# Order of late loads, splits, table loads and filler products in a kernel of two transformer blocks

## The edit

- Loads of the last part wait until the third pair of gathers has landed (`yg_in2`); the row `gfb` is asked for behind the third of them.
- In `step(6)` ScalarE scales the gathered rows before it makes the splits of the last part's weights; before, the splits came first.
- In the HGRN2 branch ScalarE loads the table with logarithm and exponential once ahead of each chain; splits of later groups are put between the chain's operations; the steps of a head's output (squares, root, high part) are cut apart and partly moved ahead; the hooks of TensorE stand at other places.
- In the last group of the state space mixer one split comes earlier, the last product of the second tile is ahead of the sum of squares, and 20 filler products follow.
- `keep_running` forms products that nobody reads (128 x 256, into a part of `M` that is free): 32 and 12 at the start, 15 in each of the four `pair` calls, 20 behind the state space mixer, 15 ahead of the last part.

```diff
...
                 sp.wait_ge(s("experts_done"), 1)
-                sp.dma_start(gfb[:, :], I["g_final_2"].partition_broadcast(P)).then_inc(s("wr_in"), 16)
+                sp.wait_ge(s("yg_in2"), 32)
                 for n in range(n_moe, len(units)):
                     load_unit(n)
+                    if n == n_moe + 2:
+                        sp.dma_start(gfb[:, :], I["g_final_2"].partition_broadcast(P)).then_inc(s("wr_in"), 16)
             if moe:
...
 
-            def step(r):
+            def step(r, ahead_of=None):
                 ln_table()
...
                             V.send(A(yg[:, t, 0, :], yg[:, t, 0, :], ACT.Copy, scale=gate[:, 0, t:t + 1]), s("gate_steps"))
+                        else:
+                            advance(ahead_of)
                         if t >= 2:
...
 
-            def hg_chain(jp):
+            def hg_chain(jp, g):
 
+                if jp == 0:
+                    ln_table()
                 act.wait_ge(s("hf_f"), jp + 1)
                 V.send(A(fk[:, :, :], fk[:, :, :], ACT.Ln), s("lnf_ready"))
+                if jp:
+                    hg_k3_high(1)
+                    advance(g + 3, groups[g + 3]["subs"][0][0] + 1)
                 act.wait_ge(s("bcum_ready"), jp + 1)
                 V.send(A(fk[:, :, :], bcum[:, :, :], ACT.Exp), s("eb_ready"))
+                if jp:
+                    advance(g + 3)
                 act.wait_ge(s("qd_ready"), jp + 1)
...
 
-            def hg_k3(n):
+            def hg_k3_squares(n):
                 act.wait_ge(s("hg_out"), n + 1)
                 V.send(A(hsq[:, :], M[:, 0, :], ACT.Square), s("osq_ready"))
+
+            def hg_k3_root(n):
+                ln_table()
                 act.wait_ge(s("osum_ready"), n + 1)
                 rsqrt(rstd[:, :], M[:, 1, :], 1.0 / P, s("orstd_ready"))
+
+            def hg_k3_high(n):
                 act.wait_ge(s("on_ready"), n + 1)
...
                         act.wait_ge(s("ssq_ready"), n_ysq // 3 * 3 + j)
-                    if j == 2:
+                    if j == 2 or (j == 0 and G["w"] == "m_w_out"):
                         advance(g + 2)
...
                         ssd_exp(j, 3)
+                        advance(g + 3, groups[g + 3]["subs"][0][0] + 1)
                         ssd_ecs(j)
...
                         advance(g + 2)
-                        hg_k3(1)
+                        hg_k3_squares(1)
                 elif k == "hg_q":
...
                     advance(g + 2)
-                    hg_chain(j)
+                    if j == 1:
+                        hg_k3_root(1)
+                    hg_chain(j, g)
                 elif k == "hg_og":
...
                     V.send(A(sog[:, 2 * j:2 * j + 2, :], banks, ACT.Sigmoid), free)
+                    advance(g + 2)
                     if j == 0:
...
                     else:
-                        advance(g + 2)
-                        hg_k3(0)
+                        hg_k3_squares(0)
+                        hg_k3_root(0)
+                        hg_k3_high(0)
                 elif k == "gate_a":
...
                         advance(g + 2)
-                        hg_k3(2)
+                        hg_k3_squares(2)
+                        hg_k3_root(2)
+                        hg_k3_high(2)
                 elif k == "up_a":
...
                         act.wait_ge(s("mid_ready"), groups[group_no["up_b", j - 1]]["pair"] + 1)
+                    else:
+                        advance(g + 2)
+                        hg_k3_squares(3)
                     act.wait_ge(*done)
...
                     if j == 0:
-                        advance(g + 2)
-                        hg_k3(3)
+                        hg_k3_root(3)
+                        hg_k3_high(3)
                 elif k == "up_b":
...
                         phase[0] = 1
-                        advance(g + 2)
-                        step(6)
+                        step(6, g + 2)
                         continue
...
                            s("bcum_ready") if i else None)
+                if jp:
+                    advance(g + 3, groups[g + 3]["subs"][0][0] + 1)
                 dve.wait_ge(s("eb_ready"), jp + 1)
...
                 V.link(TN(ke[:, :, :], ke[:, :, :], kx[:, :, :], ALU.mult), s("hg_ops_ready"))
+                if jp:
+                    advance(g + 3)
 
...
                         ssd_m(j, 3)
+                        advance(g + 3, groups[g + 3]["subs"][0][0] + 1)
                         ssd_y(j)
...
 
+            def keep_running(o, q, n):
+
+                pe.wait_ge(s("hi_ready"), q + 1)
+                for _ in range(n):
+                    mm(o, w_hi[:, q % 4, 0, 0:P], w_hi[:, q % 4, 0, :], start=True, stop=True)
+
             def ada_sum(u):
...
                 tile_products(g + 1, 4, False)
-                ssd_ynorm(n)
                 tile_products(g + 1, 5, False)
+                ssd_ynorm(n)
+                keep_running(M[:, 0, 256:512], groups[g]["subs"][0][0], 20)
 
...
 
-            HG_HOOKS = {("hg_og", 0): {3: [(0, 0)]}, ("hg_og", 1): {1: [(1, 0)], 3: [(2, 0)]},
-                        ("hg_f", 1): {0: [(3, 0)], 3: [(0, 1)]}, ("hg_q", 1): {1: [(1, 1)], 3: [(2, 1)]},
+            HG_HOOKS = {("hg_og", 1): {0: [(0, 0)], 2: [(1, 0)]},
+                        ("hg_f", 1): {0: [(2, 0)], 1: [(3, 0)], 3: [(0, 1)]}, ("hg_q", 1): {1: [(1, 1)], 3: [(2, 1)]},
                         ("gate_a", 0): {0: [(3, 1)]},
                         ("gate_a", 1): {0: [(0, 2)], 2: [(1, 2)]}, ("up_a", 1): {0: [(2, 2)], 1: [(3, 2)]},
-                        ("gate_b", 0): {1: [(0, 3)], 2: [(1, 3)], 3: [(2, 3)]}, ("up_b", 0): {0: [(3, 3)]}}
+                        ("gate_b", 0): {0: [(0, 3)], 1: [(1, 3)], 2: [(2, 3)], 3: [(3, 3)]}}
 
...
                 pe.wait_ge(*read_out(g))
+                keep_running(M[:, 1, 256:512], groups[g + 1]["subs"][0][0], 15)
 
...
             step(0)
+            keep_running(M[:, 2, 0:256], 0, 32)
             ada_rows()
+            keep_running(M[:, 2, 0:256], 0, 12)
             for g, G in enumerate(groups):
...
                         step(6)
+                        keep_running(M[:, 2, 0:256], groups[g + 1]["subs"][0][0], 15)
             for g, us in ada_at.items():
```

More of the change, by code:

```diff
@@ L2531, in last_state_group @@
                 tile_products(g + 1, 4, False)
+                tile_products(g + 1, 5, False)
                 ssd_ynorm(n)
-                tile_products(g + 1, 5, False)
+                keep_running(M[:, 0, 256:512], groups[g]["subs"][0][0], 20)
             def last_tiles(g, G):
```

## What the kernel has to compute

```python
# first block: layer 0 short convolution, layer 1 a chunked state space mixer (SSD); each is followed by a SwiGLU FFN
h = rmsnorm(x, norm_g[i, 0]) * (1.0 + scale) + shift       # scale, shift, gate from silu(c) @ ada_w
y = ssd_mixer(h, ...)                                      # 8 groups of heads, chunked recurrence, then y @ w_out
x = x + gate * rmsnorm(y, norm_g[i, 1])
x = x + gate * rmsnorm(swiglu_ffn(h, f_w_in[i], f_w_out[i]), norm_g[i, 3])
# second block
z = rmsnorm_2(x, g_mix) @ w_in
u, v, hq, hf, hi, hog, gate_a, gate_b = split(z)
y_a = gmlp_branch(gelu(u), gelu(v), ...)
# hgrn2_branch, 4 heads, chunks of 64:
f = lb + (1.0 - lb) * sigmoid(hf); k = 1.0 - f
b = cumsum(log(f)) within a chunk
q_dec, k_inv, k_end = silu(hq) * exp(b), k * exp(-b), k * exp(b_last - b)
o = mask(q_dec k_inv^T) v + q_dec S;  S = exp(b_last) * S + k_end^T v
y_b = rms(o) * norm_g * sigmoid(hog)
x = x + (sigmoid(gate_a) * (y_a @ w_up_a) + sigmoid(gate_b) * (y_b @ w_up_b)) @ w_out
x = x + hier_moe(rmsnorm_2(x, g_ffn))                      # 32 experts, top 2 per token; rows scaled and summed
h = rmsnorm_2(x, g_ple)
x = x + sigmoid(h @ w_pg) * (p @ w_ple)
out = rmsnorm_2(x, g_final)
```

## The kernel as it stood

| | |
|---|---|
| median of 3 runs | 2642.81 us (2640.69 to 2642.91) |
| the profiled execution, its own time | 2640.65 us |
| its span | 2638.9 us |
| TensorE busy | 2445.2 us, 93% |
| VectorE busy | 1593.3 us, 60% |
| ScalarE busy | 1236.3 us, 47% |
| GpSimd busy | 189.0 us, 7% |
| mean granted TensorE clock | 0.968 of full speed |
| chain that ended last | PE 69%, DMA 12%, DVE 8%, ACT 7%, issue 3% |

### Profiler output for the unedited kernel

How to read it: one execution, slowest core, us unless ns; L and a number is a source line. 1 busy time by engine, 2 the same in 40 slices (tenths; PEclk the granted TensorE clock), 3 DMA queues, 4 the chain that set the end, 5 groups by cost and what they waited for, 6 DMA issues and landing times.

```text
span 2638.9 us, 30504 instructions
## 1 busy us (share of the span) xinstructions
PE 2445.2 (93%) x11912; PEld 1963.5 (74%) x11928; DVE 1593.3 (60%) x1906; ACT 1236.3 (47%) x1370; POOL 189.0 (7%) x182
## 2 busy tenths in 40 slices
PE   6999999999899999899999999899969999999957
PEld 4888888888777787688888888778656666666646
DVE  5776764655667647553323346443369988988843
ACT  3224322224455545442222344432258888888832
POOL 1001000000000000000000100000003322222010
PEclk7999999999999999999999999999979999999979
DMA  6752555542222221123232232123359999999841
GB/s 228 263 181 96 194 174 171 180 159 80 64 64 72 72 80 64 48 72 102 89 106 84 92 100 80 48 72 104 114 198 390 401 399 401 400 399 401 359 136 56
DMA packets 249228, 448.31 MB, mean 170 GB/s; under 512 B 13952, under 2 KB 214556, under 8 KB 222748
## 3 DMA queue, kind: packets, MB, share of 16 engines
q1 hardware_dynamic: 239500, 415.27, 44.1%
q0 software_dynamic: 5344, 18.09, 2.1%
q10 hardware_dynamic: 4272, 13.37, 1.3%
HBM read 429.92 MB, written 16.78 MB: 169 GB/s over the span
## 4 chain that ended last, share of the span: by engine, by line
PE 69%; DMA 12%; DVE 8%; ACT 7%; issue 3%; POOL 0%; SPq 0%; ACTq 0%; DVEq 0%; another core or an unknown queue 0%; POOLq 0%
PE pj L2106 17%; PE pj L2108 17%; PE pj L2107 17%; DMA eraw<-in_w_dram 9%; ACT ew_hi L1014 3%; DVE ew_lo L1712 2%; PE pj L2602 1%; PE pj L2605 1%; PE pj L2604 1%; PE M L2205 1%; DMA raw<-in_a_w_in_dram 1%; PE M L2305 1%; PE M L2306 1%; DVE w_lo L1366 1%; PE M L2594 1%
## 5 line engine op out<-in xcount | busy, mean ns | idle before, releaser
L1366 DVE TENSOR_TENSOR w_lo<-raw,w_hi 128x1024 fp32r<-128x1024 f32 (+1 forms) x300 | 356.0, 1219 | 495.5 <-ACT w_hi L820 494.8
L2106 PE MATMUL pj<-h_hi,w_hi 128*128 128x512 f32 x1488 | 601.1, 404 | 25.8 <-DVE w_lo L1366 17.0
L2108 PE MATMUL pj<-h_hi,w_lo 128*128 128x512 f32 x1488 | 584.7, 393 | 0.0
L2107 PE MATMUL pj<-h_lo,w_hi 128*128 128x512 f32 x1488 | 584.6, 393 | 0.0
L1712 DVE TENSOR_TENSOR ew_lo<-eraw,ew_hi 128x2048 fp32r<-128x2048 f32 x198 | 452.1, 2289 | 67.9 <-ACT ew_hi L1014 66.2
L1014 ACT ACTIVATE ew_hi<-eraw 128x2048 fp32r<-128x2048 f32 x198 | 378.6, 1914 | 63.8 <-PE pj L2314 27.3
L820 ACT ACTIVATE w_hi<-raw 128x1024 fp32r<-128x1024 f32 (+1 forms) x300 | 298.6, 1036 | 178.8 <-PE pj L2108 133.6
L2106 PEld LDWEIGHTS pj<-h_hi,w_hi 128*128 128x128 f32 x1488 | 283.0, 190 | 92.8 <-issue 34.2
L2108 PEld LDWEIGHTS pj<-h_hi,w_lo 128*128 128x128 f32 x1488 | 282.1, 190 | 61.1
L2107 PEld LDWEIGHTS pj<-h_lo,w_hi 128*128 128x128 f32 x1488 | 283.1, 190 | 58.5 <-issue 2.2
L2305 PE MATMUL M<-ew_hi,xgT 128*128 128x512 f32 x528 | 212.1, 402 | 1.9 <-DVE xgT L1717 1.9
(11 more groups left out here) (490 smaller groups left out, 3537.9 us busy)
## 6 DMA issues: line engine op xcount, KB each, us to landing
eraw<-in_w_dram SPq DMA_DIRECT2D x198, 1024.0 KB, 11.8
raw<-in_ada_w_dram SPq DMA_DIRECT2D x48, 1024.0 KB, 5.1
raw<-in_f_w_in_dram SPq DMA_DIRECT2D x44, 1024.0 KB, 5.0
raw<-in_w_in_dram SPq DMA_DIRECT2D x20, 1024.0 KB, 5.1
raw<-in_f_w_out_dram SPq DMA_DIRECT2D x16, 1024.0 KB, 5.0
raw<-in_m_w_in_dram SPq DMA_DIRECT2D x16, 1024.0 KB, 5.3
raw<-in_a_w_in_dram SPq DMA_DIRECT2D x12, 1024.0 KB, 5.6
y_rows<-ytok ACTq DMA_DIRECT2D x33, 256.0 KB, 6.4
```

Source lines behind the costliest of these rows:

```text
L1366: V.send(TN(w_lo[:, q % 4, 0:z - b, :], raw[:, n % 3, b - s0:z - s0, :], w_hi[:, q % 4, 0:z - b, :].bitcast(F32), ALU.subtract), s("lo_rea ...
L2106: mm(o, wh, hi[:, k, :], start=k == 0, stop=False)
L2107: mm(o, wh, lo[:, k, :], start=False, stop=False)
L2108: ins = mm(o, wl, hi[:, k, :], start=False, stop=k == G["nk"] - 1)
```

## Forecast, written ahead of the run

TensorE was taken to bound the kernel nearly everywhere (93% busy), so its idle stretches and the low clock after them count. Terms 10 + 9 + 9 + 3 = 31 us, minus some overlap, gave 2613 us, range 2603 to 2626.

## On the chip

Run time went down by 1.3%.

| | before | after |
|---|---|---|
| median | 2641.75 us (2637.56 to 2642.91, 4 runs) | 2607.22 us (2602.22 to 2609.89, 4 runs) |
| span of the profiled execution | 2638.9 us | 2605.9 us |
| TensorE busy | 2445.2 us | 2444.9 us |
| mean granted TensorE clock | 0.968 | 0.979 |

The kernel is faster by 1.3%: the ratio is 0.9869, 95% interval 0.9855 to 0.9882. That is 34.5 us by the medians and 33.0 us by the two spans.

A forecast was written before the change was run, and what follows sets the result against it.

The forecast's parts named there:

- The HGRN2 branch: HGRN2 stretch: waits for a low split (7.2 us), the last head's low part (4.3 us) and the first chain shrink, 9 us.
- weight splits inside the second chain: HGRN2 stretch: remove the 7.2 us low-split wait, but lengthen the chain about 3 us against two saved 1.3 us table loads.
- The last part: Behind the experts: first block scaled near 2531 instead of 2541.4 us, two squares now behind the splits; about 10 us.
- The clock: Falls vanish in the HGRN2 stretch, behind four norm ladders, at the start and ahead of the last part: about 9 us.
- The end of the state space mixer: Mixer's end keeps its 4.7 us wait and saves about 3 us of a later split's wait and clock.
- The experts: Expert stage, bound by its weight stream: untouched by the change.

## Afterwards

### Why the prediction was right in its total and wrong in its parts

The forecast was 2613 us with a range of 2603 to 2626 us, and the kernel took 2607.22 us. The main cause is in the HGRN2 branch of the second block. There the chain of logarithm, scan and exponentials on ScalarE and VectorE, the splits queued behind it and the last steps of a head's output made TensorE wait 16.3 us in four places, and its clock fell to the lower of its two levels, 1.2 GHz, behind three of them. With the change the waits are 5.9 us and the clock does not fall in the branch (granted clock 0.94 before, 1.00 after). The branch is 17.7 us shorter; put back alone as it was, it costs 17.5 us by the traces and 15.5 us by the medians (2622.71 us).

**The HGRN2 branch: 9 us of waits were forecast and came (10.4 us), and the clock gave 7.2 us more there.** The size of the waits was right; the step that failed is the reason given. The forecast held that weight splits inside the second chain take away the longest wait, 7.2 us, and never spoke of the places at which TensorE enters the recurrence. With those splits alone taken out of the chain the kernel took 2610.96 us, 3.7 us more. With only the hooks of TensorE (the places of the recurrence's small products) as before it took 2618.94 us, 11.7 us more. The first head's scores then stood ahead of twelve large products (2.7 us) and not behind them, so TensorE waited 3.4 us for the chain where it now waits 0.6 us. The last head's products stood 2.7 us later, and the wait for its low part was 3.6 us and not 1.8 us. The clock fell behind both waits.

With only the table loads as before the kernel took 2614.79 us, 7.6 us more. Each head's root is a logarithm and an exponential, and a second load of 1.28 us stood between them. In the branch the three cost 10.6, 7.5 and 3.6 us when undone one at a time. That is 21.7 us together and more than the whole 17.7 us, but it does not show that they overlap. All three kernels had one more fall of the clock near 1695 to 1700 us than the kernel after. The kernel without fillers, whose code and waits in this branch are those of the kernel after, had that fall too, and its branch took 1.5 us longer. So up to 1.5 us of each figure, and of the 17.7 us, is chance; without it the three add up to 17.2 us. The steps of the heads that were cut apart and moved were put back only together with the rest.

The same table loads seen in the trace, first before and then after, at the root of the first head:

```profile
1662.16 1.28 ACT L830 ACT_TABLE_LOAD   x1
1664.83 0.69 ACT L830 ACTIVATE rstd<-M,epsc 128x512 f32<-128x512 f32 x1 [1.38 <-PE M L2285]
1665.53 1.28 ACT L831 ACT_TABLE_LOAD   x1
1666.83 0.63 ACT L831 ACTIVATE rstd<-rstd 128x512 f32<-128x512 f32 x1
```

```profile
1646.23 1.28 ACT L828 ACT_TABLE_LOAD   x1
1649.30 0.69 ACT L832 ACTIVATE rstd<-M,epsc 128x512 f32<-128x512 f32 x1 [1.79 <-PE M L2321]
1650.02 0.63 ACT L833 ACTIVATE rstd<-rstd 128x512 f32<-128x512 f32 x1
```

In the first chain the second load cost nothing, because it lay inside the wait for VectorE's scan: the exponential starts 3.61 us behind the logarithm's start in both kernels (1632.20 and 1635.81 us before, 1619.39 and 1623.00 us after).

The Trainium skill, page "ScalarE: Activation LUTs", section "Table sets: the hidden batching unit", says that one set holds both logarithm and exponential, so that the pair needs one load; the traces agree, two loads at each root before and one after. Its section "What ACT_TABLE_LOAD costs" gives about 1283 ns for the load, which the 1.28 us here match, and 2.66 us with a drain; no drain shows here, as the root's exponential starts 1.31 us behind the end of its logarithm, with the load of 1.28 us between them.

**The last part: about 10 us were forecast, 5.5 us are measured in this trace.** The forecast was that the gathered rows are scaled sooner once the late weights and their splits come behind them. That came: scaled rows stand 6.7 us behind the first gather instead of 17.2 us, and TensorE's waits for them fell from 20.8 to 11.4 us. The term was too large because part is given back. Splits of the late weights now stand ahead of two squares, and TensorE waits 2.3 us for these. The products that follow ran at a granted clock of 0.93 over 72 us in the profiled run. Five other kernels with the same order gained 6.6 to 9.2 us in the part, and the one that gained most had 1.00 over the same 72 us. With the old order put back alone the kernel took 2612.62 us, 5.4 us more, and gained 0.6 us in the part.

**The clock: 9 us were forecast over the whole kernel, 7.2 us came in the HGRN2 branch alone, which has no fillers.** The forecast named the start, the last part and the four norms that are worked in halves of the tokens (ladders) as well and counted on short filler products there. Without any filler the kernel took 2608.83 us, 1.6 us more, within the scatter. At the first ladder the clock stayed up without fillers as well (saved 1.5 us either way), and at the second it fell in five of seven kernels, four of them with fillers. In the two with fillers where it did not fall, the stage took as long as before: TensorE waited 1.5 and 1.9 us for the norm's low part where it had waited 3.3 and 0.3 us, so the time that the clock gave was waited a little later. At the fourth the clock stayed up in all six kernels with fillers and fell for 3.4 us without, but 0.2 to 0.6 us were saved either way. Only at the third ladder do fillers shorten the kernel: 1.4 us saved in all six kernels with them, 0.1 us lost without. At the start kernels with fillers had a granted clock of 0.86 to 0.94 over the first 60 us, and the one without 0.77, but at 150 us they were 1.0 to 4.4 us ahead and the one without 1.6 us. One kernel was 6.2 us ahead at 75 us and 1.3 us at 90 us: the next weights were not there yet, and the lead became a wait.

**The end of the state space mixer: 3 us were forecast, 4.8 us came.** The forecast let the 4.7 us wait for the last low part stand; it shrank to 3.7 us, as the last product now runs ahead of the sum of squares. A 2.3 us wait for a split is gone and one for a square fell from 2.2 to 0.9 us, which fits the earlier split; the two edits were not put back alone. The 20 fillers have no part in it: 4.8 us were saved without them too.

**The experts were called untouched; by the traces they took 3.0 us longer.** No edit touches them. The kernel after and the six kernels with a part put back or left out lie between 1.3 us saved and 4.4 us lost against the one trace of before, with no order that follows an edit, and runs of one kernel differ by up to 10 us. This is left as scatter of the weight stream; it was not tested by itself. The 1.6 us that all seven save at the head of the state space mixer, where the change has no edit, are one fall of the clock at 692 us in the trace of before (granted 0.91 over 680 to 700 us), behind a wait of 2.1 us, that none of the seven has. Why it has gone is not settled.

The total was near because errors went both ways, and that part is luck. Against the trace of before the branch gave 17.7 us, the last part 5.5 us, the mixer's end 4.8 us, the start 4.4 us, the ladders 2.0 us and the head of the mixer 1.6 us; the experts took 3.0 us back. That is 33.0 us, where 31 us were forecast.

### What to carry to other kernels

Price a wait of TensorE in front of a dependent small product twice: by its length, and by the low clock that can follow it (3.4 us lost in 10 us behind waits of 3.4 and 3.6 us here). A higher clock is worth its microseconds only where the next products are not held up by another wait, which is why fillers gained 1.4 us at one norm and nothing at two others. Here the cure that paid most was to move the place at which the dependent product enters, so that large products already at hand run first; moved hooks were worth 11.7 us, filler products that nobody reads 1.6 us in eight places, which is within the scatter. Undo the parts of such a change one at a time, because a trace shows that the waits went, but not which edit took them.

### What the runs showed of the hardware that was not expected

Whether the clock falls behind the same wait differs from kernel to kernel with identical code in that stage. Behind the same 3.2 us wait in the HGRN2 branch it fell in the kernel without fillers and not in the kernel after (0.83 and 1.00 over 10 us). At the second of the norms worked in halves it fell in five kernels of seven and not in the other two (the stage took 1.5 or 0.4 us longer than before, against 0.0 us); in the last part the granted clock was 0.93 or 1.00 over the same 72 us. At the first of these norms the kernel without fillers kept 1.00 over 240 to 260 us, where the kernel before had 0.91, behind a wait of 3.0 us in both. The Trainium skill, page "TensorE: Matmul & The Clock Gate", says in Part 1 that the count of slow matmuls at a kernel's start varies from run to run; these traces agree, since in six kernels with the same code up to there the granted clock over the first 60 us was 0.86 to 0.94, and the lead over the kernel before at 75 us between 1.1 and 7.0 us. One trace therefore can't price a single fall; the same stage in seven kernels beside each other could.
